# Attention units with two heads of each parity; MLP transposes between groups, results paced, first loads in another order

## The edit

- A prompt unit e of a key/value head no longer holds the four heads of parity e but heads 4e to 4e + 3: two of each parity. Its four score matmuls alternate between partitions 0 to 63 and 64 to 127 of queries and keys and between two PSUM banks. Its two products with the values, of 512 columns each on one half of the output partitions, become four of 256 that alternate between the halves. The sinks of prompt units are put in the new order. Sample units stay as they were.
- The first tile's query group goes ahead of the transposes of the key cache; the wait for the second part of the constants moves to the pooling; the loads of the value cache and of w_pool are issued after weight blocks 5 and 11.
- The 16 transpose batches of the MLP's second part are put behind every second one of the first 32 down groups of the first part's last round.
- The first part's 18 halves of results are finished over 30 up groups of the second part, not over the first 18.

```diff
--- before.py
+++ after.py
@@ -270,11 +270,11 @@
             place(("K", k, m))
         for i in range(nb):
             place(("V", k, i))
+        for ci in range(4):
+            place(("q", k, 0, ci))
         if k == 0:
             for n in range(8):
                 place(("kh", n))
-        for ci in range(4):
-            place(("q", k, 0, ci))
         for kind, g, c in SLOTS[nb][0]:
             if kind in ("q", "u"):
                 place((kind, k, g, c))
@@ -307,13 +307,12 @@
                 for c in range(8):
                     for ct in range(nct):
                         place(("up", p, e, c, ct), 8)
-            if e == 8 and p == 0:
-                for n in range(16):
-                    place(("h2", 1, n), 8)
             if e:
                 for a in range(4 * nt):
                     j, tb = (a % 4, a // 4) if p == 1 and e == 8 else (a // nt, a % nt)
                     place(("dn", p, e - 1, j, tb), 8)
+                    if e == 8 and p == 0 and a % 2 and a < 32:
+                        place(("h2", 1, a // 2), 8)
 
     def sources2():
 
@@ -578,11 +577,13 @@
             cast_w(m)
         gp.dma_start(out=ckb[:], in_=ck.rearrange("b k c -> k b c")).then_inc(ck_in, 16)
         gp.dma_start(out=cstb[:, 0:C_ID], in_=cst_d[:, 0:C_ID]).then_inc(c_pool, 16)
-        gp.dma_start(out=vhist[:], in_=cv.rearrange("b k c -> k b c")).then_inc(hist_in, 16)
-        gp.dma_start(out=wpool_sb[:], in_=w_pool.rearrange("g (kc p) n -> p g kc n", p=128)).then_inc(wpool_in, 16)
         for m in range(4, 2 * NBLK):
             if is_cast(m):
                 cast_w(m)
+            if m == 5:
+                gp.dma_start(out=vhist[:], in_=cv.rearrange("b k c -> k b c")).then_inc(hist_in, 16)
+            if m == 11:
+                gp.dma_start(out=wpool_sb[:], in_=w_pool.rearrange("g (kc p) n -> p g kc n", p=128)).then_inc(wpool_in, 16)
             if m == 5:
                 gp.wait_ge(hT_act, 8)
                 gp.dma_start(out=uh[0:120], in_=spool.rearrange("(g b) t c -> (b t) g c", g=2)).then_inc(uh_in, 16)
@@ -685,9 +686,12 @@
                 group(b, banks[b][:, 0:512 - c0], lambda kc: hT[:, kc, i * 128:(i + 1) * 128],
                       lambda kc: w(kc)[:, c0:512], 16)
             owed.append(2)
+            w = pair_take()
+            for ci in range(4):
+                q_group(k, 0, ci, w)
+            owed.append(2)
             if k == 0:
                 pe.wait_ge(ck_in, 16)
-                pe.wait_ge(c_pool, 32)
                 for n in range(8):
                     b = take(("kh", n), kh_act if n % 2 else kh_dve, n // 2 + 1)
                     for b8 in range(8):
@@ -698,10 +702,6 @@
                             if b8 == 0:
                                 pay(m)
                     m.then_inc(mm_full[b], 1)
-            w = pair_take()
-            for ci in range(4):
-                q_group(k, 0, ci, w)
-            owed.append(2)
 
         def q_group(k, g, ci, w):
             T = TILES[k][1] * 128
@@ -765,10 +766,12 @@
                     m = pe.matmul(banks[bank][rows, c0 + 128:c0 + 256], lhsT=lhs, rhs=kT2[pr, g, 128:256], start=True,
                                   stop=True, tile_position=(64 * e, 32 * b4))
             else:
-                for ci in range(4):
-                    m = pe.matmul(banks[S0 + ci // 2][:, (ci % 2) * 256:(ci % 2 + 1) * 256],
-                                  lhsT=qT[pr, g % 2, ci, i * 128:(i + 1) * 128], rhs=kT2[pr, g, i * 128:(i + 2) * 128],
-                                  start=True, stop=True)
+                for c2 in range(2):
+                    for half in range(2):
+                        pr = slice(64 * half, 64 * half + 64)
+                        m = pe.matmul(banks[S0 + half][:, c2 * 256:(c2 + 1) * 256],
+                                      lhsT=qT[pr, g % 2, 2 * e + c2, i * 128:(i + 1) * 128],
+                                      rhs=kT2[pr, g, i * 128:(i + 2) * 128], start=True, stop=True)
             m.then_inc(s_full, 1)
             n_s += 1
 
@@ -805,8 +808,10 @@
                                   tile_position=(0, 64 * e))
             else:
                 for kb in range(2):
-                    m = pe.matmul(banks[AV][po, :], lhsT=vbuf[:, i + kb, v], rhs=PT[:, r, kb, :], start=(kb == 0),
-                                  stop=(kb == 1), tile_position=(0, 64 * e))
+                    for half in range(2):
+                        m = pe.matmul(banks[AV][64 * half:64 * half + 64, e * 256:(e + 1) * 256],
+                                      lhsT=vbuf[:, i + kb, v], rhs=PT[:, r, kb, half * 256:(half + 1) * 256],
+                                      start=(kb == 0), stop=(kb == 1), tile_position=(0, 64 * half))
             m.then_inc(v_full, 1)
             n_v += 1
 
@@ -836,6 +841,7 @@
                         pe.wait_ge(u_rdy, 2 * (m0(k) + nb))
                         if k == 0:
                             pe.wait_ge(uh_in, 16)
+                            pe.wait_ge(c_pool, 32)
                         else:
                             pe.wait_ge(carry_rdy, 2 * k)
                     pool_group(k, 2 * g)
@@ -932,9 +938,6 @@
                                     if kc == 15:
                                         m.then_inc(mm_full[b], 1)
                         owed.append(2)
-                if e == 8 and p == 0:
-                    for q in range(16):
-                        h2_transposes(1, q)
                 if e == 0:
                     continue
                 u8 = upT[p][(e - 1) % 2]
@@ -955,6 +958,8 @@
                     group(b, banks[b][:], lambda kc: u8[:, kc, tb * 128:(tb + 1) * 128], lambda kc: wj[:, kc, :], 8)
                     if tb == nt - 1 and not (e == 8 and p == 1):
                         owed.append(1)
+                    if e == 8 and p == 0 and a % 2 and a < 32:
+                        h2_transposes(1, a // 2)
 
     def scalar_program():
         ac = nc.scalar
@@ -1028,12 +1033,12 @@
                         c0 = 256
                     ac.activation(out=vbuf[:, 1 + a, :], in_=banks[b][:, c0:c0 + 256], func=AF.Copy).then_inc(v_rdy, 1)
                 else:
-                    if k == 0 and a == 0:
+                    q_evac(k, 0, a)
+                    if k == 0 and a == 3:
                         for m in (1, 3, 5, 7):
                             b = full(("kh", m))
                             ac.activation(out=khT[:, m // 2, 8:16, :],
                                           in_=bankb[b][:].rearrange("p (b k) -> p b k", b=8), func=AF.Copy).then_inc(kh_act, 1)
-                    q_evac(k, 0, a)
                 if k and n in (0, 3, 5):
                     i = 1 + (0, 3, 5).index(n)
                     if i < TILES[k - 1][1]:
@@ -1381,12 +1386,9 @@
                                 residual(4, a // 4)
                             if a in (3, 7, 11):
                                 normed_x1(4, a // 4)
-                        if p == 1 and n_final < 18:
+                        if p == 1 and e < 2 and (16 * e + a + 1) * 18 // 30 > n_final and n_final < 18:
                             final_half(0, n_final)
                             n_final += 1
-                if e == 8 and p == 0:
-                    for q in range(16):
-                        h2_evac(1, q)
                 if e == 0:
                     continue
                 if e == 1 and p == 0:
@@ -1405,6 +1407,8 @@
                     else:
                         ve.wait_ge(dn_rdy, dn_no(p, e - 2, j, tb) + 1)
                         ve.tensor_tensor(out=piece, in0=banks[b][:], in1=piece, op=ALU.add).then_inc(dn_rdy, 1)
+                    if p == 0 and e == 8 and a % 2 and a < 32:
+                        h2_evac(1, a // 2)
                     if p == 1 and e == 8 and j == 3:
                         ve.wait_ge(ss_done, 36 + 4 * tb + 4)
                         ve.tensor_reduce(out=ms2[:, tb:tb + 1], in_=ssq2[:, 4 * tb:4 * tb + 4], axis=AX.X,
@@ -1460,8 +1464,10 @@
     gvec = np.ascontiguousarray(np.stack([g.reshape(16, 128).T for g in gl], axis=1).reshape(128, 48))
     gbc = np.ascontiguousarray(np.stack([np.broadcast_to(f(g)[0], (128, D)) for g in (norm_attn_post, norm_mlp_post)]))
 
-    sk = f(attn_sinks)[0].reshape(4, 4, 2).transpose(0, 2, 1).reshape(8, 4)
-    prompt = np.broadcast_to(sk.reshape(1, 32), (128, 32))
+
+    heads = f(attn_sinks)[0].reshape(4, 2, 2, 2)
+    prompt = np.broadcast_to(heads.transpose(0, 1, 3, 2).reshape(1, 32), (128, 32))
+    sk = heads.reshape(4, 4, 2).transpose(0, 2, 1).reshape(8, 4)
     ci = (np.arange(128) % 32) // 8
     sample = np.repeat(sk[:, ci].T, 4, axis=1)
     sinks = np.ascontiguousarray(np.concatenate([prompt, sample], axis=1))
```

## What the kernel has to compute

```python
h = rmsnorm(x, norm_attn_pre)
q, k, v, u, ga, gp = split(h @ w_in)      # 2048, 256, 256, 1024, 2048, 2048 columns
a = window_attention(q, k, v, sinks)      # 32 heads of 64, 4 key/value heads (8 heads share one), window 128
p = pool_branch(u_hist, u, w_pool) * pool_scale   # means over 2, 4, 8, 16 rows, less u; 4 matmuls 256x512
mixed = sigmoid(ga) * a + sigmoid(gp) * p
x = x + rmsnorm(mixed @ w_out, norm_attn_post)
h2 = rmsnorm(x, norm_mlp_pre)
f = square(relu(h2 @ w_up)) @ w_down      # 2048 -> 8192 -> 2048
x = x + rmsnorm(f, norm_mlp_post)
# softmax of 256 masked scores a query (this block of 128 keys and the one before it);
# the sink adds exp(sink - m) to the denominator. In the sample group the keys are 128 of a cache and 8 new ones.
```

## The kernel as it stood

| | |
|---|---|
| profiled execution's own time | 3794.97 us |
| its span, slowest core (core 2) | 3793.7 us |
| spans of the cores | 3767.4 to 3793.7 us |
| granted TensorE clock, by core | 0.956 to 0.961 |
| busy: TensorE, its weight loads, VectorE, ScalarE, GpSimd | 90%, 45%, 41%, 26%, 7% |
| HBM read, written | 602.56 MB, 89.91 MB |

### Profiler output for the unedited kernel

The page is one execution under the profiler, slowest core; times in us unless marked ns, Lnnn a source line. Parts: engine busy times, 40 slices in busy tenths (PEclk is TensorE's granted clock), DMA queues, the critical chain, the costliest instruction groups (busy, mean ns, idle before and its releaser), DMA issues.

```text
span 3793.7 us, 52335 instructions; the slowest of 8 cores (3767.4 to 3793.7 us)
## 1 busy us (share of the span) xinstructions
PE 3413.8 (90%) x18728; PEld 1710.9 (45%) x18728; DVE 1570.6 (41%) x2944; ACT 973.1 (26%) x2516; POOL 273.5 (7%) x394
## 2 busy tenths in 40 slices
PE   3789699978898899898899999999987999999996
PEld 2344344434454454454455555555543444444442
DVE  1366246633564564564322233223345322223336
ACT  2355236522553553551111000100021000000002
POOL 1000120012001002000100000000000000000000
PEclk9899899989999999999999999999998999999998
DMA  9867885878437337436654444444559655454664
GB/s 195 165 119 150 188 248 131 183 186 227 153 126 255 146 129 257 159 134 187 117 78 67 68 67 70 69 63 67 78 106 218 99 77 75 66 83 67 89 122 144
DMA packets 244424, 495.95 MB, mean 131 GB/s; under 512 B 9326, under 2 KB 201326, under 8 KB 215036
## 3 DMA queue, kind: packets, MB, share of 16 engines
q0 software_dynamic: 204224, 253.72, 40.7%
q1 hardware_dynamic: 39948, 238.89, 18.2%
HBM read 602.56 MB, written 89.91 MB: 183 GB/s over the span
## 4 chain that ended last, share of the span: by engine, by line
PE 67%; DMA 16%; DVE 7%; ACT 4%; issue 4%; another core or an unknown queue 1%; POOL 1%; DVEq 0%; ACTq 0%; SPq 0%; POOLq 0%
PE bank L648 39%; PE bank L927 25%; DMA wsl<-w_in 6%; DMA wsl<-wscr 3%; DMA wsl<-w_out 2%; ACT P L1053 2%; DVE sS L1229 2%; DVE small L1233 2%; PE bank L808 1%; DMA xr<-xp 1%; PE bank L769 1%; DMA cstb<-cst 1%; PE bank L783 1%; ACT PT L1063 1%; DMA wsl<-w_up 1%
## 5 line engine op out<-in xcount | busy, mean ns | idle before, releaser
L648 PE MATMUL bank<-wsl,upT 128*128 128x512 bf16 x4352 | 946.3, 380 | 8.9 <-DMA wsl<-w_down 4.6
L648 PE MATMUL bank<-hT,wsl 128*128 128x384 bf16 (+1 forms) x4000 | 814.2, 361 | 99.4 <-DMA wsl<-w_in 38.5
L648 PEld LDWEIGHTS bank<-wsl,upT 128*128 128x128 bf16 x4352 | 426.4, 98 | 525.4 <-issue 16.1
L648 PEld LDWEIGHTS bank<-hT,wsl 128*128 128x128 bf16 x4000 | 389.9, 101 | 482.7 <-issue 191.9
L1154 ACT ACTIVATE ta<-bank 128x384 f32<-128x384 f32 (+1 forms) x320 | 156.9, 531 | 1533.3 <-PE bank L927 1494.3
L927 PE MATMUL bank<-h2Ta,wsl 128*128 128x384 bf16 x3072 | 503.7, 327 | 17.9 <-DMA wsl<-w_up 15.6
L1407 DVE TENSOR_TENSOR acc<-bank,acc 128x512 f32<-128x512 f32 x476 | 327.2, 691 | 454.8 <-PE bank L648 454.8
L1377 DVE TENSOR_TENSOR upT<-ta 128x384 bf16<-128x384 f32 (+1 forms) x320 | 185.2, 609 | 733.8 <-ACT ta L1154 733.8
L927 PE MATMUL bank<-h2Tb,wsl 128*128 128x512 bf16 x2048 | 446.2, 381 | 24.6 <-DMA wsl<-w_up 24.6
L927 PEld LDWEIGHTS bank<-h2Ta,wsl 128*128 128x128 bf16 x3072 | 301.5, 98 | 219.6 <-issue 21.8
L927 PEld LDWEIGHTS bank<-h2Tb,wsl 128*128 128x128 bf16 x2048 | 200.9, 98 | 268.8 <-issue 29.3
(11 more groups left out here) (121 smaller groups left out, 2020.0 us busy)
## 6 DMA issues: line engine op xcount, KB each, us to landing
wsl<-wscr SPq DMA_DIRECT2D x136, 1024.0 KB, 6.9
wsl<-w_up POOLq DMA_DIRECT2D x64, 1024.0 KB, 10.0
wsl<-w_down POOLq DMA_DIRECT2D x64, 1024.0 KB, 11.8
wsl<-w_in POOLq DMA_DIRECT2D x42, 1024.0 KB, 16.4
wscr<-wsl SPq DMA_DIRECT2D x38, 1024.0 KB, 9.3
xr<-xp POOLq DMA_DIRECT2D x29, 1024.0 KB, 15.0
x1s<-f POOLq DMA_DIRECT2D x17, 1024.0 KB, 11.7
yp<-acc SPq DMA_DIRECT2D x32, 512.0 KB, 5.5
```

What stands on the lines that cost most here:

```text
L648: m = pe.matmul(out, lhsT=lhs_of(kc), rhs=rhs_of(kc), start=(kc == 0), stop=(kc == kcn - 1))
```

## Timing with the edit

New time over old: 0.9847, so faster.

The changed kernel takes 0.9847 of the time before, with a 95% interval of 0.9816 to 0.9878: 1.5% faster, about 58 us (3800.07 x 0.0153). Its four runs are 3737.34, 3746.88, 3870.08 and 4198.68 us; in the last two some cores ran slower at a lower granted clock, and such runs, the 4294.66 us of the kernel before among them, are left out of every ratio here. The profiled execution took 3737.34 us, with spans of 3700.2 to 3736.1 us. The forecast was 3712 us, range 3678 to 3760.

What follows compares the result with a forecast made beforehand. Tile 0 was taken to run behind its first transfers, later attention on TensorE and, in dense stretches, a loop through it. The sum was 3800 - 45 - 15 - 16 - 12 = 3712 us, range 3678 to 3760.

Steps and rivals of the forecast that it cites:

- the likeliest class, faster by over 2%: Whole kernel: a time more than 2% below the 3800 us before, given a chance of 0.60.
- The way to miss that had been named as the strongest: Row halves do not overlap, or softmax loop and weights absorb half the attention gain, and the start gives nothing: about 3750 us.
- The halves overlap, row halves too: Prompt units: alternating halves take products and scores to about 0.3 us each; for row halves no row showed overlap.
- 0.5 us saved a unit: Prompt units: products from 0.52 and scores from 0.54 us to about 0.3 each, 0.5 us less a unit.
- Both shortened pieces lie in the loop that holds up TensorE, so it gains even where TensorE waits: Later attention stages: products and scores lie in a loop through TensorE, so shortening them shortens its turns despite waits.
- The units of tile 0 are hidden behind weights: Tile 0's 24 prompt units and part of tile 1's gain nothing; about 90 of 128 count.
- 45 us forecast: Attention: 0.5 us less a unit over about 90 counted prompt units gives 45 us.
- 15 us from another order of the first loads: Start: of TensorE's 18.4 us wait for the constants, 15 us are gained with queries first; the bytes remain.
- 16 us from the second part's transposes laced between down groups: MLP: transposes holding TensorE from 2756.2 to 2781.4 us would cost some 9 us when laced, gaining 16 us.
- 12 us from finishing the first part's results over 30 up groups and not 18: MLP second part: pacing gives back about 12 us of the 24.6 us wait for w_up.

## Looking back

### Why the prediction was right, and where its terms were off

The main cause of the outcome: the changed kernel takes 0.9847 of the time before (0.9816 to 0.9878), and the largest part comes from attention units whose halves overlap on TensorE. With the old units put back alone the kernel took 31.4 us more to its last matmul (3725.6 against 3694.2 us, mean of eight cores). The gain is no larger because in tiles 2 to 4 only about 12 of the 29.5 us that TensorE saves came through: in 31 of 71 turns from one unit's softmax mask to the next, VectorE starts the mask straight behind its own earlier work, and in the dense stretches VectorE and ScalarE form a loop that holds no TensorE work. These turns got 0.5 us shorter in all, the other 40 got 10.5. The forecast was 3712 us. The range held the time, but the gain was 88 us in the sum and 58 us on the chip (61.9 by the mean of the stages), and the likeliest class, faster by over 2%, was missed. Of the missing 26 us, 12 are the first loads and 11 the attention. The way to miss that had been named as the strongest, half of the attention gain absorbed and nothing from the start, about 3750 us, is close to what happened.

(A tile is one of the five groups of row blocks of the attention part. A unit is the attention of four heads on one block. Tile 0 holds 24 prompt units, tile 1 32, tiles 2 to 4 72.)

- **The halves overlap, row halves too** (held; it had been called the open point). The two scores of a pair, on the lower and the upper 64 partitions, start 4 ns apart. Scores went from 0.54 to 0.33 us a unit and the products with the values from 0.55 to 0.34.
- **0.5 us saved a unit** (mis-sized: 0.41). Two pairs of 256 columns are 0.24 us; the rest of the 0.33 is a gap of about 0.09 us before the next matmul, which uses the whole array: 0.20 us from the last pair's start to it, where pairs follow each other after 0.12. That gap was there before as well (0.20 us behind a last score, 0.11 between scores) and does not halve. Ahead of the products it is the same: 0.26 us from a whole-array matmul of 384 columns to the first of them, against 0.16 to another whole-array matmul. The Trainium skill, page "TensorEngine Tiling (Array Packing)", section "Key Properties", says "Mode switching requires drain". The trace agrees, with the 0.09 us at each such change.
- **Both shortened pieces lie in the loop that holds up TensorE, so it gains even where TensorE waits** (the step that failed, for part of the turns). In the dense stretches of tile 2 the chain goes mask, row maximum, exponentials, normalization, gate and the next mask, all on VectorE and ScalarE, in 8.17 us a turn before and 8.18 after the change. Of the 71 turns in tiles 2 to 4, 31 have the mask straight behind VectorE's own work, and they gained 0.5 us in all; at 0.41 us each that is some 13 of the 17 us that did not come through. In most of the other 40 the mask waits for the scores, as the prediction had it: one such turn went from 7.91 to 7.52 us, and together they gained 10.5 us. TensorE's work was shorter and its idle time longer: 111.6 us before, 127.3 after in tiles 2 to 4, 15.7 of the 27.0 us by which its busy time fell. With the row maximum cut to 32 of 256 scores (0.29 us in place of 1.22) the alternation was worth 25.5 us in these tiles (923.8 against 898.3 us), with the full maximum about 12 (955.7 against 943.5, means of two and four kernels; single pairs give 6 to 17). The same Trainium skill page has, in its section "PSUM Bottleneck", the remark that tiling speeds up TensorE and not the evacuation. The trace agrees: the mask step, which reads the scores out of PSUM, took 1.29 us a unit before and after. But here it was less this read than the order of the softmax steps on VectorE.
- **The units of tile 0 are hidden behind weights** (not borne out, but open in size). With the old units put back alone tile 0 was 9 us longer than the mean of three kernels with new units and the same order of loads (381.8 against 372.7), of 9.8 us that 24 units save; with the old order of loads the units were worth 8.9 us (384.6 against 375.7), but with the short row maximum only 2.2 (368.8 against 366.6), where the three kernels alone differ by 7 us. Waits for weights stayed the same (45.2 us with old units, 44.0 with new). A slot of the weight ring is released by TensorE's progress, so a faster TensorE would ask for the next block earlier; that reason is argued, not tried. In tile 1 nearly all came through: 12.5 of 13.1 us, and 10.8 with the short maximum. Its matmul groups are of 512 columns (3.6 us, against 2.8 in tile 2), and waits for transposed probabilities hardly moved (8.4 and 8.9 us). Misjudging tile 0 one way and tiles 2 to 4 the other (36 us forecast there, 12 measured) partly cancelled, which was luck: 45 us forecast, about 34 measured.
- **15 us from another order of the first loads** (mis-sized: about 3, within the spread). The wait for the constants, 16.8 us, went as forecast; the wait for w_in, the next weights, in tile 0 grew from 28.7 to 44.0 us. The moved transfers still go over the same DMA engines, whose busy share in tile 0 was 0.83 before and 0.87 after. With the old order put back alone the whole changed by 1.5 us.
- **16 us from the second part's transposes laced between down groups** (held: 14). With the transposes in one block again and nothing else changed, the stretch from the first part's last up round to the second part's first up matmul took 210.2 us in place of 196.3. Some 9 us are waits for the loads of their input; the rest goes with the clock, 0.97 granted in that stretch with the block and 0.998 without. Behind waits of 6.00 and 5.49 us 16 transposes took 1.86 us at 1.2 GHz, and 1.05 us for the last 16 at 2.4 GHz.
- **12 us from finishing the first part's results over 30 up groups and not 18** (held: 11). With this pacing taken out alone the second part took 923.7 us in place of 912.9, and waits for w_up went from 12.8 to 23.2 us.

### What to carry to other kernels

Before a saving on one engine is counted, follow the chain of waits through two or three turns of the loop and list which engines occur in it, as neighbouring turns can close in different ways; then compare the loop's period with that engine's own work. An engine that runs in program order can close a loop (mask of the next unit behind normalization of this one) that no shortening elsewhere can touch. A wait that a reordering removes counts only if the transfer that ended it was not merely the first of a queue of bytes that must all arrive: here 16.8 us of one wait went and 15.3 us of the next came.

### What the runs showed of the hardware

Two 64-row matmuls on different row halves, into different PSUM banks, ran side by side: starts 4 ns apart, pairs of 256 columns 0.12 us apart. Two with 64 output columns on different column halves of one bank did so as well: starts 3 to 4 ns apart when they had not waited, four of 256 columns in 0.34 us with the gap behind them. Changing between such tiles and the whole array, or between the two kinds, cost about 0.09 us each time. Between 2780 and 2900 us, where the MLP's second part starts, a 1 MB w_up block needed a median of 23.9 to 29.6 us to land with the results stored in a burst (mean of the eight cores 27.7) and 14.2 to 27.5 us with them paced (mean 20.5), against 10.3 us over the whole changed kernel (core 7). In the kernel before, TensorE ran nothing but the 128 key-cache transposes behind the 18.4 us wait for the constants (79.7 to 84.8 us, core 2), and the granted clock rose from 0.50 to 1.00 at 82.8 us, amid them; it did so on all eight cores.
